# Expert outputs summed in PSUM over all lots, tokens gathered from the residual, and a second expert matrix held beside the weight ring

**Profiler page.** The page is one execution under the profiler, slowest core; times in us unless marked ns, Lnnn a source line. Parts: engine busy times, 40 slices in busy tenths (PEclk is TensorE's granted clock), DMA queues, the critical chain, the costliest instruction groups (busy, mean ns, idle before and its releaser), DMA issues.

```text
span 688.0 us, 9015 instructions
## 1 busy us (share of the span) xinstructions
PE 600.8 (87%) x3654; PEld 341.1 (50%) x3654; DVE 246.9 (36%) x738; ACT 122.4 (18%) x296; POOL 16.3 (2%) x18
## 2 busy tenths in 40 slices
PE   8999899999984959598999999999999894866894
PEld 6888546544441414142875874447533451423522
DVE  2545724544323224032210615526244440404023
ACT  3044615110000000002202423314200000000014
POOL 1320000000000000000100000000000000000001
PEclk9999999999998879799999999999999997979799
DMA  8996967599999999999994123669799999999995
GB/s 329 426 386 215 413 260 284 200 422 422 420 421 421 421 422 420 417 418 380 413 410 185 60 117 123 244 274 397 309 422 420 422 420 421 422 421 420 418 403 184
DMA packets 39427, 240.79 MB, mean 350 GB/s; under 512 B 4208, under 2 KB 8928, under 8 KB 14416
## 3 DMA queue, kind: packets, MB, share of 16 engines
q1 hardware_dynamic: 36912, 232.78, 83.1%
q0 software_dynamic: 1792, 6.62, 2.7%
q10 hardware_dynamic: 672, 0.70, 0.3%
HBM read 239.01 MB, written 4.51 MB: 354 GB/s over the span
## 4 chain that ended last, share of the span: by engine, by line
PE 56%; DMA 20%; SPq 16%; DVE 5%; issue 1%; ACT 1%; DVEq 0%; ACTq 0%
PE bank L1516 32%; PE bank L738 22%; DMA ring<-in_up 16%; SPq L907 9%; SPq L892 3%; DMA ring<-in_down 3%; SPq L896 2%; SPq L915 2%; PE bank L1527 1%; DMA h<-in_x 1%; PE bank L1702 1%; DVE h L725 0%; PE bank L1704 0%; PE bank L1703 0%; DVE scratch L569 0%
## 5 line engine op out<-in xcount | busy, mean ns | idle before, releaser
L738 PE MATMUL bank<-ring,uT 128*32 128x512 f32 x1024 | 132.0, 657 | 54.5 <-DMA ring<-in_up 54.5
L738 PEld LDWEIGHTS bank<-ring,uT 128*32 128x32 f32 x1024 | 38.2, 119 | 140.6 <-issue 138.7
L1516 PE MATMUL bank<-uT,ring 128*128 128x256 f32 x400 | 89.6, 381 | 0.4 <-DVE uT L1285 0.4
L1516 PEld LDWEIGHTS bank<-uT,ring 128*128 128x128 f32 x400 | 75.0, 190 | 11.9 <-issue 1.3
L705 DVE TENSOR_TENSOR silhs<-silhs,bank 128x256 f32<-128x256 f32 x16 | 6.7, 421 | 182.2 <-ACT silhs L536 182.2
L738 PE MATMUL bank<-ring,hT 128*32 128x512 f32 (+1 forms) x528 | 59.1, 570 | 9.2 <-DVE hT L707 8.3
L738 PEld LDWEIGHTS bank<-sel,u 128*128 128x128 f32 x512 | 58.4, 192 | 13.6 <-issue 13.6
L738 PE MATMUL bank<-scratch,wT 128*128 128x512 f32 (+1 forms) x136 | 63.1, 589 | 0.2
L738 PE MATMUL bank<-sel,u 128*128 128x128 f32 x512 | 61.4, 278 | 1.1 <-DVE sel L667 1.1
L1516 PE MATMUL bank<-ring,u 128*128 128x512 f32 x128 | 57.8, 600 | 0.0
L725 DVE TENSOR_TENSOR h<-h,bank 128x512 f32<-128x512 f32 (+1 forms) x68 | 44.6, 656 | 16.3 <-PE bank L738 14.6
(11 more groups left out here) (179 smaller groups left out, 539.9 us busy)
## 6 DMA issues: line engine op xcount, KB each, us to landing
ring<-in_gate SPq DMA_DIRECT2D x64, 1024.0 KB, 23.4
ring<-in_up SPq DMA_DIRECT2D x64, 1024.0 KB, 26.0
ring<-in_down SPq DMA_DIRECT2D x54, 1024.0 KB, 19.0
ring<-in_stream SPq DMA_DIRECT2D x12, 2048.0 KB, 21.5
ring<-in_down SPq DMA_DIRECT2D x8, 512.0 KB, 18.6
ring<-in_down SPq DMA_DIRECT2D x16, 256.0 KB, 7.5
bias_rows<-short_rows POOLq DMA_DIRECT2D x2, 1536.0 KB, 27.2
ring<-bias_rows POOLq DMA_DIRECT2D x2, 1024.0 KB, 15.4
```

The lines of the kernel that those rows point to most:

```text
L738: return nc.tensor.matmul(o, lhsT, rhs, start=start, stop=stop, **kw)
L1516: return carry(nc.tensor.matmul(o, lhsT, rhs, start=start, stop=stop, **kw))
```

**Starting point.**

| | us |
|---|---|
| median of three runs | 690.7 (690.18 to 693.29) |
| the profiled execution, its own time | 689.81 |
| its span in the profile | 688.0 |
| PE busy | 600.8 (87%) |
| DVE busy | 246.9 (36%) |
| ACT busy | 122.4 (18%) |

**Computes.**

```python
def rms_norm(x, g):
    return x * lax.rsqrt(jnp.mean(x * x, axis=-1, keepdims=True) + RMS_EPS) * g
...
def hier_moe(u, w_group, b_group, w_router, b_router, w_gate, w_up, w_down):
    ...
    g_sel = jnp.argmax(glog, axis=-1)                       # one of 4 groups for each token
    g_gate = jnp.take_along_axis(gprob, g_sel[:, None], axis=-1)
    ...
    top_p, top_i = lax.top_k(jax.nn.softmax(elog_g, axis=-1), EXPERT_TOPK)   # 2 of its 8 experts
    top_p = top_p / jnp.sum(top_p, axis=-1, keepdims=True)
    expert_id = g_sel[:, None] * EXPERTS_PER_GROUP + top_i
    combine = ...                                           # g_gate * top_p at the expert's column
    def chunk(args):
        xc, cc = args
        h = jax.nn.silu(jnp.einsum('nd,edf->nef', xc, w_gate)) * jnp.einsum('nd,edf->nef', xc, w_up)
        h = h * cc[..., None]
        return jnp.einsum('nef,efd->nd', h, w_down)
    ...

def reference(x, ...):
    h = x                                                   # (1, 256, 1024)
    for layer in range(2):
        u = rms_norm(h, norm_mix[layer])
        h = h + (odd_mixer if layer % 2 else even_mixer)(u, ...)
        u = rms_norm(h, norm_ffn[layer])
        h = h + hier_moe(u, ...)                            # 32 experts, 1024 -> 256 -> 1024
    return rms_norm(h, norm_final)
```

**Modification.** Three things are changed together. First, the combination of all eight lots of a layer accumulates in four PSUM banks (4 to 7), and DVE adds them to `h` once per layer; the down products move to banks 0 and 1, the partial sums of lots 0 and 7 to banks 2 and 3. Second, tokens are gathered by PE straight from `h`, read with a stride of eight columns, and the reciprocal norm is put into `sel`: with a token's two places a and b, the entry at place n is (n - (a + b)) * n compared with -a * b. ScalarE's scaled copy is gone. Third, the tile `u`, now free, holds one down matrix of lot 5, which is asked for together with the one of lot 6; the ring slot concerned takes one matrix in place of two.

```diff
@@ -54,7 +54,7 @@
 RING_ORDER = (0, 1, 2, 9, 5, 7, 6, 8, 3, 4)
-SPARE = (LOTS - 2) * FIRST + FIRST - 1
+SPARE = ((LOTS - 3) * FIRST + FIRST - 1, (LOTS - 2) * FIRST + FIRST - 1)
 IN_ODD = (3, 4, 0, 1, 2, 9)
@@ -265,6 +265,8 @@
         flags = sb("flags", [P, 2])
+        both = sb("both", [P, TT])
+        product = sb("product", [P, TT])
@@ -291,7 +293,7 @@
         gfinal = area(OUT[0], 0, [D])
-        resident = (spare[:, :], view(uT, D, [D]))
+        resident = {LOTS - 3: (u[:, 0, :], u[:, 1, :]), LOTS - 2: (spare[:, :], view(uT, D, [D]))}
@@ -332,7 +334,7 @@
             for i in range(ITEMS):
-                A.plan(("expert", l, i), RING_ORDER[i % ARENA], 1 if i == SPARE else 2 if i < ITEMS - 2 else LOT)
+                A.plan(("expert", l, i), RING_ORDER[i % ARENA], 1 if i in SPARE else 2 if i < ITEMS - 2 else LOT)
@@ -458,7 +460,7 @@
         PLACING = 3
-        AWAY = -65536.0
+        AWAY = -2048.0
@@ -517,7 +519,7 @@
-            return bank[3 * tt] if a > HALF else bank[6 + tt]
+            return bank[4 + 2 * tt + a // HALF][:, a % HALF:]
@@ -529,7 +531,7 @@
                         act.wait_ge(sem("stacked"), split_lots(q, g) * LOT + e - 1)
-                    nc.scalar.activation(part[e], bank[4 + e][:, :], ACT.Copy).then_inc(sem("part_ready"), 1)
+                    nc.scalar.activation(part[e], bank[2 + e % 2][:, :], ACT.Copy).then_inc(sem("part_ready"), 1)
                 act.wait_ge(sem("stacked"), (split_lots(q, g) + 1) * LOT)
@@ -537,7 +539,7 @@
             act.wait_ge(q.y_done, it + 1)
-            nc.scalar.activation(ys[:, 0, :], bank[4][:, :], ACT.Copy).then_inc(q.y0_ready, 1)
+            nc.scalar.activation(ys[:, 0, :], bank[0][:, :], ACT.Copy).then_inc(q.y0_ready, 1)
             if by_column(q, g):
@@ -661,11 +663,16 @@
+            V.tensor_tensor(both[:, :], cur[:, :, 0], cur[:, :, 1], ALU.add)
+            V.scalar_tensor_tensor(out=product[:, :], in0=cur[:, :, 0], scalar=-1.0, in1=cur[:, :, 1],
+                                   op0=ALU.mult, op1=ALU.mult).then_inc(q.sel_step, 1)
+            dve.wait_ge(q.sel_step, n * 4 + 1)
             for tt in range(TT):
-                V.tensor_scalar(sel[:, tt, :], c("iota"), cur[:, tt, 0:1], None, ALU.is_equal).then_inc(q.sel_step, 1)
-                dve.wait_ge(q.sel_step, n * 3 + tt + 1)
-                V.scalar_tensor_tensor(out=sel[:, tt, :], in0=c("iota"), scalar=cur[:, tt, 1:2],
-                                       in1=sel[:, tt, :], op0=ALU.is_equal, op1=ALU.add).then_inc(q.sel_built, 1)
+                V.scalar_tensor_tensor(out=sel[:, tt, :], in0=c("iota"), scalar=both[:, tt:tt + 1], in1=c("iota"),
+                                       op0=ALU.subtract, op1=ALU.mult).then_inc(q.sel_step, 1)
+                dve.wait_ge(q.sel_step, n * 4 + tt + 2)
+                V.tensor_scalar(sel[:, tt, :], sel[:, tt, :], product[:, tt:tt + 1], st[:, 4 + tt:5 + tt],
+                                ALU.is_equal, ALU.mult).then_inc(q.sel_built, 1)
             for tt in range(TT):
@@ -673,7 +680,7 @@
             V.tensor_scalar(cur[:, :, :], cur[:, :, :], float(P), None, ALU.subtract).then_inc(q.sel_step, 1)
-            dve.wait_ge(q.sel_step, n * 3 + 3)
+            dve.wait_ge(q.sel_step, n * 4 + 4)
...
@@ -712,21 +719,24 @@
                     A.spent(dve, q.key(g, LOT))
-                    V.tensor_copy(ys[:, 1, 0:FE], bank[5][:, 0:FE]).then_inc(q.y1_ready, 1)
-                    cuts = ((0, HALF), (HALF, HALF + FE), (HALF + FE, D))
+                    V.tensor_copy(ys[:, 1, 0:FE], bank[1][:, 0:FE]).then_inc(q.y1_ready, 1)
                 else:
                     q.down_done(dve, g, it)
-                    V.tensor_copy(ys[:, 1, :], bank[5][:, :]).then_inc(q.y1_ready, 1)
-                    cuts = ((0, HALF), (HALF, D))
-                for i, (a, b) in enumerate(cuts):
-                    for tt in range(TT):
-                        dve.wait_ge(q.combined, it * 4 + 2 * q.pieces + (2 * i + tt + 1))
-                        dst = h[:, tt, a:b]
-                        V.tensor_tensor(dst, dst, sums(tt, a)[:, 0:b - a], ALU.add)\
-                         .then_inc(q.added, 1)
-                    if ending and g == LOTS - 1 and i == 0:
-                        dve.wait_ge(q.added, it * 4 + 2 * q.pieces + 2)
-                        V.memset(flags[:, 0:1], 0.0).then_inc(sem("left_added"), 1)
+                    V.tensor_copy(ys[:, 1, :], bank[1][:, :]).then_inc(q.y1_ready, 1)
+
+        def summed(dve, V, l, early):
+
+            q, last = main[l], (LOTS * (l + 1) - 1) * 4 + 2 * l
+            for hf in range(2):
+                for tt in range(TT):
+                    if early:
+                        dve.wait_ge(q.combined, last + (4 if hf else 0) + (tt + 1))
+                    dst = h[:, tt, hf * HALF:(hf + 1) * HALF]
+                    V.tensor_tensor(dst, dst, sums(tt, hf * HALF)[:, 0:HALF], ALU.add).then_inc(q.added, 1)
+                if hf == 0 and early and l == DEPTH - 1:
+                    dve.wait_ge(q.added, 4 * l + 2)
+                    V.memset(flags[:, 0:1], 0.0).then_inc(sem("left_added"), 1)
+
@@ -742,7 +752,8 @@
                 for k in range(KD):
-                    ins = mm_(bank[2 + k // 4][:, (k % 4) * P:(k % 4 + 1) * P], u[:, tt, k * P:(k + 1) * P],
+                    ins = mm_(bank[2 + k // 4][:, (k % 4) * P:(k % 4 + 1) * P],
+                              h[:, tt, :].rearrange("p (d k) -> p k d", k=KD)[:, k, :],
                               sel[:, tt, :], tt == 0 and k % 4 == 0, tt == TT - 1, skip_group_check=True)
@@ -763,15 +774,15 @@
             for e in range(LOT):
-                if g and e >= 2:
-                    pe.wait_ge(q.added, (it - 1) * 4 + 2 * q.pieces + (e + 1))
+                if e >= 2:
+                    pe.wait_ge(sem("part_ready"), split_lots(q, g) * LOT + e - 1)
                 q.landed(pe, g, e, it)
...
                     cg = SLOTS * (k % 4)
-                    ins = mm_(bank[4 + e][cg:cg + SLOTS, :].rearrange("p (w f) -> p w f", w=2),
+                    ins = mm_(bank[2 + e % 2][cg:cg + SLOTS, :].rearrange("p (w f) -> p w f", w=2),
                               xg[:, k, e * SLOTS:(e + 1) * SLOTS], w[:, k], k < 4, k >= 4)
@@ -782,14 +793,12 @@
-        def pe_combine(pe, q, g, it, a, b, banks_used):
+        def pe_combine(pe, q, g, it, a, b):
...
             for tt in range(TT):
-                if banks_used:
-                    pe.wait_ge(q.added, it * 4 + 2 * q.pieces + (tt + 1))
-                mm_(sums(tt, a)[:, 0:b - a], wT[:, g % 2, tt * P:(tt + 1) * P], flat[:, a:b], True, True)\
-                    .then_inc(q.combined, 1)
+                mm_(sums(tt, a)[:, 0:b - a], wT[:, g % 2, tt * P:(tt + 1) * P], flat[:, a:b],
+                    q in main and g == 0, True, skip_group_check=True).then_inc(q.combined, 1)
...
@@ -857,14 +866,16 @@
                     downs += [[both[:, e, j, :] for j in range(2)] for e in range(2)]
-                if q in main and g == LOTS - 2:
-                    pe.wait_ge(sem("resident_landed"), 32 * (q.l + 1))
-                    downs[LOT - 1] = resident
+                if q in main and g in resident:
+                    pe.wait_ge(sem("resident_landed"), 64 * (q.l + 1))
+                    downs[LOT - 1] = resident[g]
                 for hf in range(2):
+                    if hf and g + 1 < LOTS:
+                        pe.wait_ge(q.w_ready, it + 2)
                     for j in range(2):
...
                             ce = e * SLOTS
-                            ins = mm_(bank[4 + hf][ce:ce + SLOTS, :], hT[:, j, ce:ce + SLOTS],
+                            ins = mm_(bank[hf][ce:ce + SLOTS, :], hT[:, j, ce:ce + SLOTS],
                                       downs[e][j][:, hf * HALF:(hf + 1) * HALF], j == 0, j == 1)
@@ -875,7 +886,7 @@
                     pe.wait_ge((q.y0_ready, q.y1_ready)[hf], it + (0 if hf else q.pieces) + 1)
-                    pe_combine(pe, q, g, it, hf * HALF, (hf + 1) * HALF, hf == 1)
+                    pe_combine(pe, q, g, it, hf * HALF, (hf + 1) * HALF)
@@ -923,10 +934,11 @@
                         if l:
-                            A.spent(sp, ("expert", l - 1, SPARE))
-                        whole = w_down[l, (LOTS - 1) * LOT - 1].rearrange("(p j) d -> p j d", j=2)
-                        for j in range(2):
-                            sp.dma_start(resident[j], whole[:, j, :]).then_inc(sem("resident_landed"), 16)
+                            A.spent(sp, ("expert", l - 1, SPARE[1]))
+                        for g_, tiles in resident.items():
+                            whole = w_down[l, (g_ + 1) * LOT - 1].rearrange("(p j) d -> p j d", j=2)
+                            for j in range(2):
+                                sp.dma_start(tiles[j], whole[:, j, :]).then_inc(sem("resident_landed"), 16)
                     A.room(sp, key)
...
@@ -1118,12 +1130,6 @@
                                      scale=1.0 / D).then_inc(sem("std_ready"), 1)
```

(35 more changed lines are left out.)

**After the run.** Slower: a run takes 3.2% more time than it did.

The changed kernel takes 714.12 us (median of 713.53, 714.12 and 3421.87) against 690.7 us before: a ratio of 1.0325 with a 95% interval of 1.0265 to 1.0384, about 23 us slower. The comparison leaves out the execution of 3421.87 us, a slow one whose cause nothing recorded tells. The profiled execution took 713.53 us, with a span of 711.7 us.

A forecast was written before the change was run, and what follows sets the result against it. Expert parts were taken as bound by weight transfers at 421 GB/s once ring slots free. 690.7 - 5.0 + 0.6 + 0.4 + 1.0 = 687.7 us; slightly less PE waiting on DVE made it 687.5, range 685.0 to 690.5.

The forecast's parts named there:

- The step that failed: Token gather: PE's strided reads of the residual were to cost little, 0.126 against 0.119 us each, 0.2 us per layer.
- The way to the other side: Gather: half-speed strided weight loads double each lot's 3.81 us and open new holes, about 696 us; slower given 0.10.
- The step on the second resident matrix: Expert weight stream: 1 MB per layer moves into the hole while the ring is full, saving 2.5 us per layer.
- The small operations before the selection: Ahead of the first token matmul: two small operations, with a wait, cost about 0.3 us per layer.
- The tail: Layer's end: the last DVE adds, two of 512 columns for four of 256, end about 0.5 us later per layer.
- The rest was hidden: Experts: the removed ScalarE scaling and the adds of seven lots were hidden, so removing them pays nothing.

**Why the prediction was wrong.**

The prediction was 687.5 us, in a range of 685.0 to 690.5; the kernel takes 714.12 us, slower and not faster. The main cause is one step: reading the residual with a stride of eight columns as the stationary operand of the gather raises each weight load from 192 to 334 ns, and with it one lot's gather from 3.81 to 7.86 us, eight times per layer. With that stride alone put into the kernel before, it took 716.48 us against 690.01 us on the same chip; with that stride alone taken out of the changed kernel, it took 686.12 us (in both, the gathered tokens have their columns in the wrong order, and the amount of work is the same). Of the 28.3 us between the spans of the profiled executions of this last kernel and the changed one, 24.9 lie in the experts of the two layers; the other 3.4 go with TensorE's clock at the start and not with the stride (last section).

**The step that failed: a strided gather costs 0.2 us per layer.** It cost about 12.2 us in layer 0 and 12.8 us in layer 1 (worked out below). The 0.2 us were read off the mixer's transposes, which take the residual at the same stride: 16 of them in 2.02 us, 0.126 us each, close to the 0.119 us of a token matmul. That compares the spacing of PE instructions of two kinds, and says little of the load. The trace of the kernel before had the right comparison one row further, in the loads of the same transposes (minimum, median and maximum in ns), first those at a stride of eight, then those of neighbouring columns:

```profile
L1527 PEld LDWEIGHTS bank<-con,h x16: 188/193/208, 327.2 to 328.9; 128*128 128x128 f32 x16
```

```profile
L1527 PEld LDWEIGHTS bank<-con,h x7: 140/141/142, 107.0 to 107.6; 128*128 128x128 f32 x7
```

The strided ones were 52 ns dearer already. In the gather the loads had no room left: they were busy for 58.4 of the 61.4 us of its matmuls in the kernel before, and for 123.1 of 126.1 us in the changed one. So the spacing went from 3.81 / 32 = 0.119 to 7.86 / 32 = 0.246 us. The Trainium skill, page TensorE: Matmul & The Clock Gate, section Back-to-back issue gap, states that the spacing in a stream of loads and matmuls is set by both; here the trace agrees: the matmuls kept their shape, the loads grew from 192 to 334 ns, and the spacing doubled with them.

**The way to the other side was seen and sized too small.** The prediction named half-speed loads as what could make the kernel slower, with 696 us. They came, and made 714. The sizing took a longer gather to matter only until the first slots come free. Counted between the changed kernel and the same kernel with the gather from neighbouring columns, from the start of the gather to the end of the adds, layer 1's experts take 212.73 against 199.96 us, 12.8 us more, in four parts:
- 4.0 us: the first ring slot comes free later (the next weights are asked for 9.8 in place of 5.8 us after the gather begins), while DMA stands still (8 GB/s in 498 to 500 us, 0 in 500 to 502).
- 2.8 us: holes in the transfers in the 30 us after, as PE hands back the slots of the first two lots too late (362 and 401 GB/s in place of 420). The size is an estimate from these rates.
- 3.3 us, the rest: a wait of PE ahead of lot 6. The last transfer that the chain names had landed at 655.22 us and the matmuls began at 658.71, 3.49 us later; with neighbouring columns they began 0.24 us after the landing. What released them is not settled. The traces of the strided kernels hold one candidate: at all five starts of a lot's gate and up matmuls that no transfer released, the transfer of a block of instructions (16 KB on queue 8) had begun 2.8 to 3.0 us before, here at 655.95. That PE waited for its instructions was not tried.
- 2.7 us: from lot 6's first matmul to the end, 46.19 against 43.49 us. The gather of lot 7 lies in it and is 4.05 us longer, and lot 6's gate and up matmuls take 0.65 us more, at a granted clock of 0.75 in place of 0.81. Against that the last lot is 2.0 us shorter (20.18 against 22.18 us), as PE no longer waits there for the last columns.

The rows of the first part, from the timelines, of the changed kernel (its gather at 492.17 and its last adds at 703.62 stand above) and of the one with neighbouring columns:

```profile
501.95 3.75 SPq L926 DMA_DIRECT2D ring<-in_down  x4
```

```profile
476.67 3.81 PE L748 MATMUL bank<-sel,h 128*128 128x128 f32 x32 [0.91 <-DVE sel L674]
...
482.44 3.75 SPq L926 DMA_DIRECT2D ring<-in_down  x4
...
675.35 1.28 DVE L735 TENSOR_TENSOR h<-h,bank 128x512 f32<-128x512 f32 x2 [1.68 <-PE bank L748]
```

The rows of the third, from the chains that ended last, in the same order (start and length in us; `issue` is time in which nothing in the profile explains the wait):

```profile
629.08 26.14 DMA ring<-in_up
655.22 3.49 issue
```

```profile
606.53 26.36 DMA ring<-in_up
632.90 0.24 issue
```

Layer 0 takes 212.23 against 200.08 us, 12.15 us more. PE had slack only in the middle, where a lot takes it 23.7 us and its twelve matrices 12.6 MB / 421 GB/s = 29.9 us. At both ends of the stream it had none.

**The step on the second resident matrix held.** It was reckoned at 2.5 us per layer, 5.0 us in all, since its transfer fits into the stretch in which the ring is full. With one matrix the changed kernel without the stride took 691.14 us and with two 686.12 us: 5.0 us. In the timelines of these two, both with the gather from neighbouring columns, the gain is 2.4 us in layer 0 (202.5 to 200.1) and 2.5 us in layer 1 (202.5 to 200.0).

**The small operations before the selection held.** Reckoned at 0.3 us per layer: in layer 1 of the changed kernel the two new operations put 0.27 us in front of the first wide one (491.02 to 491.29).

**The tail held.** The last adds were reckoned to end 0.5 us later per layer. From the start of the last combinations to the end of the adds it was 678.77 to 681.23, 2.46 us, and is 702.02 to 704.90, 2.88 us: 0.42 us more. One wide add must wait for both quarters of its tile, where four narrow ones had begun before.

**The rest was hidden, as said.** DVE's busy time fell by 33.8 us (246.9 to 213.1) and ScalarE's by 8.3 us, and the run that keeps all of this but gives up the second matrix and the stride took 691.14 against 690.01 us, a ratio of 1.0011 (0.9988 to 1.0034). The forecast of 3.2 us faster stands beside 3.9 us measured without the stride.

**What to carry to other kernels.**

Cost a strided stationary operand by its weight loads, in a row of the same kind of instruction, and not by the spacing of other matmuls; for the float32 loads measured here, two columns apart cost 4 ns and four apart 137 of the 142 ns that eight cost. An engine that is idle for a fifth of the time in the middle of a weight stream (PE was busy 39.06 of 50 us before) can still have no slack at the ends: a cost per lot counts before the first slot comes free, and again in the lots that are left when the stream runs out. And a step that takes a whole engine's pass away (here 2 us of ScalarE per tile, hidden) buys nothing by itself, but can move its price onto the engine that has to read the data as they lie.

**What the runs showed of the hardware.**

- Weight loads of 128 x 128 float32 from SBUF: 192 ns for neighbouring columns, 196 two apart, 329 four apart, 334 eight apart, the last alike from two tiles. Loads for transposes at a stride of eight cost less, 193 ns against 141 for neighbours; why the price differs there was not tried.
- The Trainium skill, page SBUF — State Buffer, section Door 1: The DMA port swizzle, puts the free stride for float32 at 4. For these weight loads the measurement differs, and decides: 4 apart took 329 ns against 192 for neighbours, and 2 apart, with 196 ns, was the widest stride tried that cost next to nothing. The same note's "need ≥2 hits per line" fits the runs.
- TensorE's clock at the very start was not the same in all profiled executions. The changed kernel in 8 to 20 us:

```profile
8.00:20.00 12.00, 12.00 (x43) 9.05 (x43) 3.48 (x9) 1.37 (x5) 1.23 (x2) 0.72 1.02 421
```

  The granted clock is 0.72 of 2.4 GHz on average there, so part of the stretch ran at 1.2 GHz; in the kernel before and in the changed kernel with neighbouring columns it is 1.00, after the same first matmuls. That first part of the mixer then ends about 3.4 us later (the gather of layer 0 begins at 127.67 in place of 124.29 us). It is in the profiled execution's 711.7 us and does not go with the stride: the run with neighbouring columns and only one matrix beside the ring shows 0.72 too, and the kernel before with the stride put in shows 1.00. The two layers' experts account for the other 24.9 us between that span and 683.4.
